# Delta rule: corner products in the last two merge levels, and another order of its steps

### Which function is being tuned?

```python
a_mat = jnp.eye(CHUNK, dtype=f32) + bc[..., None] * jnp.einsum('nbhid,nbhjd->nbhij', kc, kc) * dec_strict
rhs = jnp.concatenate([(bc * jnp.exp(Gc))[..., None] * kc, bc[..., None] * vc], axis=-1)
sol = lax.linalg.triangular_solve(a_mat, rhs, left_side=True, lower=True, unit_diagonal=True)
...
def step(s, xs):
    w_n, ub_n, kd_n, gl_n, qd_n, aqk_n = xs
    u = ub_n - jnp.einsum('bhcd,bhde->bhce', w_n, s)
    o = jnp.einsum('bhcd,bhde->bhce', qd_n, s) + jnp.einsum('bhij,bhje->bhie', aqk_n, u)
    return gl_n * s + jnp.einsum('bhcd,bhce->bhde', kd_n, u), o
```

### Which lines change?

The last level (q = 2) multiplies 64x64 corners in place of whole 128x128 tiles, copies only corners on ScalarE, and writes its corner with a plain copy. Level 1 multiplies two 32x32 pairs per head for `U` and `TET`; its transpose and copies stay whole. TensorE runs `TET` of level 1 ahead of the key-query product. On VectorE the right side stands ahead of the coupling, the solver's columns are split in another way, and the merge of level 1 and the attention mask stand ahead of the last three columns.

```diff
@@ -360,8 +360,9 @@
     LV = 3
     UB = H2 * N_BLK
     SIDES = 2 * UB
+    HALF = P // 2
     with Phase(nc, name) as ph:
-        mask = ph.sb("mask", [P, 2, LV, P])
+        mask = ph.sb("mask", [P, 2, LV - 1, P])
         raw = ph.sb("raw", [P, NT, 2 * DH])
         par = ph.sb("par", [P, 2, DH])
         ea = ph.sb("ea", [P, DH])
@@ -456,6 +457,23 @@
 
             return ap.rearrange("p (h m) -> p h m", h=1).to_broadcast([P, H2, P])
 
+        def near(d):
+
+            return slice(0, HALF) if d == 0 else slice(HALF, P)
+
+        def far(d):
+            return slice(HALF, P) if d == 0 else slice(0, HALF)
+
+        def pairs(d, q):
+
+            if q == LV - 1:
+                return [(near(d), far(d))]
+            quarter = [slice(i * P // 4, (i + 1) * P // 4) for i in range(4)]
+            return [(quarter[i], quarter[i + 1]) if d == 0 else (quarter[i + 1], quarter[i]) for i in (0, 2)]
+
+        def corner(ap, rows, cols):
+            return ap[:, :].rearrange("p (h m) -> p h m", m=P)[rows, :, cols]
+
         def side(ap, d):
             return ap[d * UB:(d + 1) * UB]
 
@@ -467,7 +485,7 @@
             @block.sync
             def _(sp):
                 for d in range(2):
-                    sp.dma_start(mask[:, d].rearrange("p l m -> p (l m)"), masks[d][:, LOW * P:(LOW + LV) * P]).then_inc(ins_in, 16)
+                    sp.dma_start(mask[:, d].rearrange("p l m -> p (l m)"), masks[d][:, LOW * P:(LOW + LV - 1) * P]).then_inc(ins_in, 16)
                 sp.dma_start(raw[:, :, :], gv.rearrange("(t p) c -> p t c", p=P)).then_inc(ins_in, 16)
                 sp.dma_start(par[:, 0, :], on_all(a_log)).then_inc(ins_in, 16)
                 sp.dma_start(par[:, 1, :], on_all(dt_bias)).then_inc(ins_in, 16)
@@ -724,6 +742,13 @@
                             pe.wait_ge(vb_done[d], m - 1)
                         product(bank_c[d], x(d, m, 1), x(d, m, 0), kq_ready[d])
 
+                def tiles(bank, lhs, rhs, spots, done):
+
+                    for h in range(H2):
+                        for at, left, right in spots:
+                            last = pe.matmul(head(bank, h)[at[0], at[1]], lhs(h)[left[0], left[1]], rhs(h)[right[0], right[1]], start=True, stop=True)
+                    last.then_inc(done, 1)
+
                 def turn_T(i, q):
                     for d in range(2):
                         if not 0 <= i < NT:
@@ -741,7 +766,10 @@
                             pe.wait_ge(Tt_done[d], i * LV)
                         else:
                             pe.wait_ge(T_copied[d], i * (LV - 1) + q)
-                        product(bank_i[d], t(d, "N", i, 3), t(d, "T0" if q == 0 else "T"), U_ready[d])
+                        if q == 0:
+                            product(bank_i[d], t(d, "N", i, 3), t(d, "T0"), U_ready[d])
+                        else:
+                            tiles(bank_i[d], t(d, "N", i, 3), t(d, "T"), [((b, a), (a, b), (a, a)) for a, b in pairs(d, q)], U_ready[d])
 
                 def TET(i, q):
                     for d in range(2):
@@ -750,7 +778,9 @@
                         pe.wait_ge(U_copied[d], i * LV + q + 1)
                         if q == 0:
                             pe.wait_ge(Tt_in[d], 16 * (i + 1))
-                        product(bank_i[d], t(d, "U"), t(d, "Tt", i), TET_ready[d])
+                            product(bank_i[d], t(d, "U"), t(d, "Tt", i), TET_ready[d])
+                        else:
+                            tiles(bank_i[d], t(d, "U"), t(d, "Tt", i), [((a, b), (b, a), (b, b)) for a, b in pairs(d, q)], TET_ready[d])
                 for n in range(-3, NT):
                     m, i, s = n + 3, n + 1, n + 1
                     state_KS(n)
@@ -764,8 +794,8 @@
                     turn_T(i, 1)
                     state_out(n)
                     U(i, 1)
+                    TET(i, 1)
                     key_query(m)
-                    TET(i, 1)
                     turn_T(i, 2)
                     U(i, 2)
                     TET(i, 2)
@@ -810,7 +840,10 @@
                         if not 0 <= i < NT:
                             continue
                         dve.wait_ge(TET_ready[d], i * LV + q + 1)
-                        dve.copy_predicated(heads(W[d]["Tt"][i % 2]), alike(mask[:, d, q, :]).bitcast(I32), heads(bank_i[d])).then_inc(Tt_done[d], 1)
+                        if q == LV - 1:
+                            dve.tensor_copy(corner(W[d]["Tt"][i % 2], near(d), far(d)), corner(bank_i[d], near(d), far(d))).then_inc(Tt_done[d], 1)
+                        else:
+                            dve.copy_predicated(heads(W[d]["Tt"][i % 2]), alike(mask[:, d, q, :]).bitcast(I32), heads(bank_i[d])).then_inc(Tt_done[d], 1)
 
                 def coupling(m):
                     for d in range(2):
@@ -892,19 +925,19 @@
                     dve.tensor_copy(XT[s % 2][:, :, :], X[s % 2][:, :, :].rearrange("p i j -> p j i")).then_inc(solved, 1)
                 for n in range(-3, NT):
                     i, m, s = n + 1, n + 3, n + 2
+                    right_side(n)
                     coupling(m)
-                    right_side(n)
                     solve_start(s)
-                    solve(s, (15, 14, 13))
+                    solve(s, (15, 14, 13, 12))
                     merge(i, 0)
-                    solve(s, (12, 11, 10))
+                    solve(s, (11, 10, 9))
                     queries(i)
-                    solve(s, (9, 8, 7))
                     state(n)
-                    solve(s, (6, 5, 4, 3, 2, 1))
+                    solve(s, (8, 7, 6, 5, 4))
+                    merge(i, 1)
+                    attention(m)
+                    solve(s, (3, 2, 1))
                     solve_end(s)
-                    attention(m)
-                    merge(i, 1)
                     merge(i, 2)
 
             @block.scalar
@@ -955,14 +988,20 @@
                         if not 0 <= i < NT:
                             continue
                         act.wait_ge(T_ready[d], i * (LV - 1) + q)
-                        copy(d, "T", bank_i[d], T_copied)
+                        if q == LV - 1:
+                            act.copy(corner(W[d]["T"], near(d), near(d)), corner(bank_i[d], near(d), near(d))).then_inc(T_copied[d], 1)
+                        else:
+                            copy(d, "T", bank_i[d], T_copied)
 
                 def copy_U(i, q):
                     for d in range(2):
                         if not 0 <= i < NT:
                             continue
                         act.wait_ge(U_ready[d], i * LV + q + 1)
-                        copy(d, "U", bank_i[d], U_copied)
+                        if q == LV - 1:
+                            act.copy(corner(W[d]["U"], far(d), near(d)), corner(bank_i[d], far(d), near(d))).then_inc(U_copied[d], 1)
+                        else:
+                            copy(d, "U", bank_i[d], U_copied)
 
                 def copy_u(n):
                     for d in range(2):
```

### What does the profiler show before the change?

One profiled execution on the slowest core, in us unless ns is written; L12 is line 12 of the kernel. 1 busy time (PEld: TensorE's weight loads), 2 busy tenths in 40 slices (PEclk: granted clock), 3 DMA queues, 4 the chain that ended last, 5 costly groups with the idle time before them and its releaser, 6 DMA issues. The chain is left out here.

```text
span 4429.1 us, 51780 instructions
## 1 busy us (share of the span) xinstructions
PE 3624.2 (82%) x18146; PEld 2903.9 (66%) x18146; DVE 2642.6 (60%) x3036; ACT 1976.7 (45%) x2426; POOL 796.4 (18%) x677
## 2 busy tenths in 40 slices
PE   5999799478674699995999998885789748999982
PEld 3877566478663588884777775462577646777772
DVE  3264377466456698996443342786433337888875
ACT  2153055344321577774222322561454116777762
POOL 0010300233220023222100000241242011111113
PEclk7999899689887799997999998796799878999996
DMA  6254520544330799997322222235421619999995
GB/s 207 70 201 165 174 108 14 145 124 125 122 134 34 288 388 394 396 396 245 114 69 85 74 73 75 100 137 203 164 68 36 181 49 364 392 392 392 392 345 205
DMA packets 448484, 846.06 MB, mean 191 GB/s; under 512 B 90855, under 2 KB 196519, under 8 KB 442155
## 3 DMA queue, kind: packets, MB, share of 16 engines
q1 hardware_dynamic: 409374, 733.76, 46.8%
q0 software_dynamic: 26704, 92.08, 5.9%
q10 hardware_dynamic: 12224, 17.83, 1.1%
HBM read 702.15 MB, written 136.70 MB: 189 GB/s over the span
## 5 line engine op out<-in xcount | busy, mean ns | idle before, releaser
L1453 DVE TENSOR_TENSOR exp_w_rest<-exp_raw,exp_w_top 128x2048 fp32r<-128x2048 f32 x402 | 910.8, 2289 | 191.4 <-ACT exp_w_top L1359 190.6
L1359 ACT CAST exp_w_top<-exp_raw 128x2048 fp32r<-128x2048 f32 x402 | 767.5, 1915 | 291.3 <-DMA exp_raw<-in_moe_w 102.4
L1260 PE MATMUL exp_up<-exp_w_top,exp_xt_top 128*128 128x512 f32 x1072 | 427.6, 399 | 8.2 <-DVE exp_xt_rest L1458 5.3
L1262 PE MATMUL exp_up<-exp_w_top,exp_xt_rest 128*128 128x512 f32 x1072 | 424.6, 396 | 0.0
L1261 PE MATMUL exp_up<-exp_w_rest,exp_xt_top 128*128 128x512 f32 x1072 | 423.7, 395 | 0.0
L3623 PE MATMUL proj_acc<-proj_h_top,proj_w_top 128*128 128x512 f32 (+1 forms) x848 | 332.9, 393 | 14.0 <-DVE proj_h_rest L3516 8.2
L3625 PE MATMUL proj_acc<-proj_h_top,proj_w_rest 128*128 128x512 f32 (+1 forms) x848 | 322.1, 380 | 0.0
L3624 PE MATMUL proj_acc<-proj_h_rest,proj_w_top 128*128 128x512 f32 (+1 forms) x848 | 321.8, 379 | 0.0
L1260 PEld LDWEIGHTS exp_up<-exp_w_top,exp_xt_top 128*128 128x128 f32 x1072 | 205.3, 192 | 53.0 <-issue 10.4
L1262 PEld LDWEIGHTS exp_up<-exp_w_top,exp_xt_rest 128*128 128x128 f32 x1072 | 204.9, 191 | 44.5
L1261 PEld LDWEIGHTS exp_up<-exp_w_rest,exp_xt_top 128*128 128x128 f32 x1072 | 205.2, 191 | 43.9
(11 more groups left out here) (579 smaller groups left out, 8330.6 us busy)
## 6 DMA issues: line engine op xcount, KB each, us to landing
exp_raw<-in_moe_w SPq DMA_DIRECT2D x210, 1024.0 KB, 13.4
exp_raw<-in_w_gate SPq DMA_DIRECT2D x64, 1024.0 KB, 9.3
exp_raw<-in_w_up SPq DMA_DIRECT2D x64, 1024.0 KB, 8.3
exp_raw<-in_w_down SPq DMA_DIRECT2D x64, 1024.0 KB, 8.8
proj_raw<-in_w_in SPq DMA_DIRECT2D x39, 1024.0 KB, 5.3
proj_raw<-in_w_mod SPq DMA_DIRECT2D x24, 1024.0 KB, 4.9
scratch_rows<-exp_y POOLq DMA_DIRECT2D x35, 512.0 KB
gdn_x<-scratch_g_t SPq DMA_DIRECT2D x16, 768.0 KB, 7.6
```

The lines of the kernel that those rows point to most:

```text
L1260: pe.matmul(out, l_top, w_top[s][:, cs], start=(kk == 0), stop=False)
L1262: last = pe.matmul(out, l_rest, w_top[s][:, cs], start=False, stop=(kk == n_k - 1))
L1359: act.copy(w_top[slot(at, u, Q)][:, :], raw[slot(at, u, R)][:, :]).then_inc(top_done, 1)
L1453: dve.tensor_tensor(w_rest[s][:, :], raw[slot(at, u, R)][:, :], w_top[s][:, :].bitcast(F32), ALU.subtract).then_inc(rest_done, 1)
```

### How fast was the old version?

| what | value |
|---|---|
| time, median of 3 | 4440.63 us (4439.46 to 4445.3) |
| the profiled execution's own time | 4430.82 us |
| span of the profile | 4429.1 us |
| PE busy (whole program) | 3624.2 us, 82% |
| DVE busy | 2642.6 us, 60% |
| first and last masked copy (L813) of the stage | start at 842.5 and 1178.5 us |
| one iteration in the steady part | 1012.69 to 1049.02 us between the same masked copy |

### Did it help?

The kernel needs nearly the same time, 0.28% less.

The changed kernel takes 4428.47 us (median of 6 runs, 4424.27 to 4434.94) against 4440.85 us before (6 runs, 4439.0 to 4445.3): a ratio of 0.9972, 95% interval 0.996 to 0.9985. It is faster by about 12 us, or 0.3%.

The account below looks back on a forecast made before the run. The solved blocks' loop was to bind at 34.6 to 34.9 us per iteration: 1.5 us less nine times, some 2 us in the last, about 15 us; with part of the gain lost, 4429 us, range 4416 to 4444.

Parts of the forecast that it names:

- Another loop would bind after the reorder: Solved blocks' way through store, T0 load, level-0 product and first merge: 19.1 + 9.9 + 5.6 = 34.6 us, before about 32.5.
- The merge chain alone would allow 32 us: VectorE's merges and the wait for the last level: alone, the change would give an iteration of about 32 us, from 36.33.
- The second merge comes 3.3 us forward: On VectorE, the second merge, pulled ahead of three solver columns, block transpose and attention mask, comes about 3.3 us forward.
- The smaller corners take 1.2 us off the last level: Last merge level: smaller corners take off about 1.2 us; ScalarE's decay exponentials between its two copies stay.
- TensorE idles some 3 us ahead of the level-0 product: TensorE idles some 3 us ahead of the level-0 product, counted against the gain.
- the strongest case for slower: Level-0 product and those behind it at half speed, first merge 3 us later, loop 37.6 us: 4451 us; slower 0.12.
- 1.5 us less, nine times, and 2 us at the end: Iterations of 34.6 to 34.9 us, 1.5 us less nine times, some 2 us in the last: about 15 us.
- the feared cost: TensorE's level-0 product and those behind it run at half speed after idling, making the first merge 3 us later.

### Why was the prediction right, and where its steps missed?

The main cause of the gain is the new order on VectorE: the second merge no longer stands behind three solver columns and the attention mask, so these run inside the wait for the last merge level. The second merge came 14.4 us behind the first (1012.42 to 1026.83) in place of 18.1 (1022.49 to 1040.58). With the orders alone, and all products whole, the kernel took 4432.26 us, ratio 0.9982, and the stage (from its first masked copy to its last output store) 338.8 us, of 345.7 before and 337.7 with the whole change. With the corner products alone it took 4442.59 us, ratio 1.0006, and the stage 351.6 us. Those runs took the orders of VectorE and TensorE together; which move inside them counts was not tested.

- **Another loop would bind after the reorder: right.** It was said that the solved blocks come later behind the first merge, and that their way (store, load of T0, level-0 product, first merge, solver) gives 34.6 to 34.9 us per iteration instead of the 32 us that the merge chain alone would allow. Measured: 34.42, 34.70, 34.58, 35.19 and 34.27 us in the five steady iterations, mean 34.63, and in four of the five the level-0 product stands idle until the T0 load (the image of the solved blocks) lands. In one of 35.19 us the way was 18.7 us from the first merge to the blocks' end, 10.8 to the start of the level-0 product and 5.6 to the next first merge; 19.1, 9.9 and 5.6 had been said. (The rows of the trace before give 9.8 and 5.5 for the last two, 34.4 in sum, so the sum was rounded up a little.) With the end of the solver put ahead of the attention mask, 1.2 us sooner, that wait was gone from the steady iterations and the stage fell from 337.7 to 331.5 us.
- **The merge chain alone would allow 32 us: too low.** In that same run, where the steady iterations no longer waited for the load, they took 33.76 to 34.52 us. The key product stands in this chain and took 1.8 us longer than before, which the 32 us did not hold.
- **The second merge comes 3.3 us forward: about right.** It came 3.7 us forward.
- **The smaller corners take 1.2 us off the last level: off in size, and no gain from them was shown.** From the second merge to the state's key product behind the last level it was 9.13 us before (1040.58 to 1049.71) and 8.11 after (1026.83 to 1034.94), 1.0 us less; over the first seven iterations after the change it was 7.93 to 8.63 us, so 0.5 to 1.2 us less. But that key product then took 3.78 us in place of 1.95, at a granted clock of 0.50 in place of 1.00: the two 64x64 products of the last level had themselves run at 0.50 (1.64 and 1.60 us), where before one whole product had taken 3.13 us and the next had run at 1.00. So TensorE was not back at the 2.4 GHz level when the key product came. This was not foreseen. With whole products in the new order the key product took 1.95 to 2.20 us in the steady iterations, and a product of the last level had the slow length (3.48 us in one iteration, with the key product at 2.20 behind it). So a product met the slow clock with and without the corners; with them it was the large one behind the level. With the corners alone, where this chain does bind, an iteration grew from 36.33 to 37.51 us. With both parts together the stage is 1.1 us shorter than with the order alone (337.7 against 338.8), from one execution each, and the times of the two overlap; what the corners add there stays open.
- **TensorE idles some 3 us ahead of the level-0 product: wrong for the steady iterations.** There it was 1.36 us at most, since the two products ahead of it, slow themselves (3.78 and 2.10 us in one such iteration, 1.95 each before), filled the time, and the level-0 product took 1.95 to 2.05 us (granted clock 1.00 in that iteration). So the strongest case for slower, a half-speed level-0 product in every iteration, did not come.
- **1.5 us less, nine times, and 2 us at the end: the sum that was mis-sized.** It gave 15 us for the stage; the stage gave 8.0. The first seven iterations saved 13.8 us. In the eighth and ninth, which have no product of a new chunk's keys ahead of the level-0 product, the wait for T0 was 4.51 and 3.27 us and the level-0 product took 3.79 us at 0.50: they grew by 3.36 and 2.70 us. The end saved 0.3 us. Sixteen filler instructions ahead of the level-0 product in those two brought it to 2.05 us, though it started no sooner, and the stage to 330.6 us. So the feared cost was real, in two iterations of nine, and the forecast had taken some of the gain off for it: 4429 us was said and 4428.47 measured. That they agree so closely is in part luck: the stage explains 8.0 us, and the other 4 lie within the interval of the ratio and were not traced to a place.

The Trainium skill ("TensorE: Matmul & The Clock Gate", section "What's actually happening") says that the array's throttled state is the default and that activity releases it. The runs agree: taking work away from TensorE made the product behind it 1.8 us longer, and adding work that nobody reads made the kernel's stage 7.1 us shorter.

### What carries over to other kernels?

When a chain is taken out of the critical loop of a software pipeline, look for the loop that was hidden behind it, above all one that goes through memory, and sum it from rows: here the gain stopped at 34.6 us per iteration, and with that wait taken out it was 33.8 to 34.5. When you make products smaller, read the granted clock of the product behind them: the time saved in the small ones can be lost in the next large one, even where their chain binds (with the corners alone, an iteration went from 36.33 to 37.51 us).

### What did the runs show of the hardware?

- Extra matrix work can make the kernel faster: sixteen unused 128x128 instructions in each of two iterations, 2.04 and 2.38 us of busy time, took 7.1 us off the stage, 5.0 of them in these two iterations.
- Products of 32x32 pairs are cheap: 32 instructions of them, for both directions, took 0.60 us after the change (the first product of level 1) and 0.93 us (the second), where 16 instructions of whole products took 1.95 each before. The ends of products are modelled in this profile.
- Three solver columns on VectorE, each operation 0.20 to 0.22 us when alone, take 1.15 to 1.32 us each while GpSimd multiplies (six GpSimd operations without a gap from 1013.91 to 1021.33; six VectorE operations from 1013.94 to 1021.40). The same columns change places under the change, and whichever stand there are the slow ones: 12, 11 and 10 before, 11, 10 and 9 after. The Trainium skill ("SBUF — State Buffer", section "SBUF: two separate sides") says that VectorE operations with two SBUF inputs and GpSimd operations take a shared pair of ports in turn, each for a whole instruction. The trace agrees: the two engines' operations end one for one, some 1.2 us apart.
